# A ten-place row ring, paid for by loading the final norm's weights per tile

## The edit

The buffer kept for the final norm's weights is dropped and the row ring gets a tenth place. The weights are now loaded for each of the 8 tiles, as a broadcast of the one row to 128 partitions, 512 KB in the destination each time, into a buffer that is idle at that place: `t2` for the first six tiles, a part of `KV` for the seventh, `px` for the eighth, whose copy the decode tokens use too. New waits: SyncE waits for the end of the tile's query projection (`uq`) before it issues the load, VectorE waits for the load before the last product, and ScalarE waits for that product before it writes `t2` again.

```diff
--- before.py
+++ after.py
@@ -116,7 +116,7 @@
     O_RV = O_RQ + 2 * RH * RDK
     O_RG = O_RV + RH * RDV
     O_GA = O_RG + RH * RDV
-    RING = 9
+    RING = 10
 
 
     w_in, w_uq, w_oa, w_ob, w_out, w_q = (a[n][0] for n in ("w_in", "w_uq", "w_oa", "w_ob", "w_out", "peer_w_q"))
@@ -163,7 +163,6 @@
 
 
         ident = sb("ident", P)
-        final_gain = sb("final_gain", D)
         kv_gain = sb("kv_gain", KVL)
         attn_gain_t = sb("attn_gain_t", KC)
         q_gain_t = sb("q_gain_t", QC)
@@ -343,6 +342,7 @@
         fd = Link(sem("front_steps"))
         pdl = Link(sem("expert_steps"))
         gain_in = signal("gain_in", 16)
+        final_gain_in = signal("final_gain_in", 16)
         row_in = [sem(f"row_arrived{i}") for i in range(RING)]
         u_used = signal("u_used", P)
 
@@ -486,6 +486,9 @@
                 sp.dma_start(maskb[:, 0:(t + 1) * P], const["mask"][:, (T - 1 - t) * P:T * P]).then_inc(mask_in.sem, 16)
             sp_blocks(sp, t, "uq")
 
+            if 2 <= t < T:
+                sp.wait_ge(w_used, used_through(t, "uq", NU - 1))
+                sp_final_gain(sp, t - 2)
             krope_ready.wait(sp, t)
             if sample:
                 sp.dma_start(out["ckv_s"].rearrange("l b s c -> (l b s) c"), z[0:NB, O_CKV:O_KR]).then_inc(ckv_stored, 16)
@@ -509,6 +512,15 @@
                 sp_rope(sp, t + 1)
                 sp_blocks(sp, t + 1, "linA")
 
+        def final_gain(t):
+
+            return t2 if t < T - 2 else KV[:, 7 * D:8 * D] if t == T - 2 else px[:, :]
+
+        def sp_final_gain(sp, t):
+
+            sp.dma_start(final_gain(t), a["final_norm_g"].rearrange("(a d) -> a d", a=1).broadcast_to([P, D])
+                         ).then_inc(final_gain_in.sem, 16)
+
         def sp_store_y(sp, t, n=P):
 
             y_ready.wait(sp, t)
@@ -539,6 +551,7 @@
         def sp_sample(sp):
 
             pv_done.wait(sp, T - 1)
+            sp_final_gain(sp, T - 2)
 
             def load_state(b):
                 sp.dma_start(s_state_buf(b).rearrange("p (h e) -> p h e", h=RH),
@@ -571,6 +584,8 @@
                     load_state(b + 2)
                 for c in range(NCH):
                     if c * NB // NCH == b:
+                        if c == 7:
+                            y_ready.wait(sp, T - 2)
                         load_pages(c)
                 s_state_new.wait(sp, b)
                 sp.dma_start(out["ret_s"][0][b:b + 1].rearrange("o h d e -> d (o h) e"),
@@ -604,6 +619,8 @@
                 sp_front(sp, t)
             sp_front(sp, T, sample=True)
 
+            u_used.wait(sp, T - 1)
+            sp_final_gain(sp, T - 1)
             DJ.wait_drained(sp, T - 1, "stateU")
             sp.dma_start(out["ret_p"][0, 0].rearrange("h d e -> d h e"),
                          state[:, :].rearrange("p (h e) -> p h e", h=RH)).then_inc(state_out, 16)
@@ -1153,6 +1170,8 @@
                 act_into(z, i * BW, b, BW, t, ACT.Tanh, 0.5)
                 act_into(z, D + i * BW, b, BW, t).then_inc(J.drained, 1)
                 yield "rg"
+            if 2 <= t < T:
+                y_ready.wait(act, t - 2)
             for i in range(2):
                 act_gained(act, J, tj, "bT", i, t2, ret_gain_t)
             for i in range(2):
@@ -1960,7 +1979,7 @@
                 V.tensor_tensor_reduce(out=bank[3 + 4 * c], in0=y[:, h], in1=y[:, h], scale=1.0, scalar=0.0, op0=ALU.mult,
                                        op1=ALU.add, accum_out=fin[:, c:c + 1]).then_inc(sums_read.sem, 1)
             sums_read.wait(dve, t)
-            dve_final_norm(dve, pdl, y, P)
+            dve_final_norm(dve, pdl, y, P, t)
 
         def dve_experts_sample(dve):
             link = pdl
@@ -1992,13 +2011,14 @@
                 link.mark(V.tensor_tensor_reduce(out=bank[4 + c][0:NB, :], in0=y[0:NB, h], in1=y[0:NB, h], scale=1.0, scalar=0.0,
                                                  op0=ALU.mult, op1=ALU.add, accum_out=fin[0:NB, c:c + 1]))
             link.join(dve)
-            dve_final_norm(dve, link, y, NB)
-
-        def dve_final_norm(dve, link, y, n):
+            dve_final_norm(dve, link, y, NB, T)
+
+        def dve_final_norm(dve, link, y, n, t):
             link(dve, V.tensor_tensor(fin[0:n, 0:1], fin[0:n, 0:1], fin[0:n, 1:2], ALU.add))
             link(dve, V.tensor_scalar(fin[0:n, 0:1], fin[0:n, 0:1], 1.0 / D, EPS, ALU.mult, ALU.add))
             r = rsqrt(dve, link, fin[0:n, 0:1], 1, fin[0:n, 2:4])
-            V.scalar_tensor_tensor(out=y[0:n, :], in0=y[0:n, :], scalar=r, in1=final_gain[0:n, :], op0=ALU.mult,
+            final_gain_in.wait(dve, min(t, T - 1))
+            V.scalar_tensor_tensor(out=y[0:n, :], in0=y[0:n, :], scalar=r, in1=final_gain(t)[0:n, :], op0=ALU.mult,
                                    op1=ALU.mult).then_inc(y_ready.sem, 1)
 
         def dve_commit(dve, t):
@@ -2031,7 +2051,6 @@
             for dst, src in ((decay_t[:, :], const["decay"]), (q_decay[:, :], const["q_decay"]),
                              (k_decay[:, :], const["k_decay"]), (iota16[:, :], const["iota16"]), (diag8[:, :], const["diag8"]),
                              (ret_eye[:, :], const["ret_eye"]),
-                             (final_gain[:, :], a["final_norm_g"].rearrange("(a d) -> a d", a=1).broadcast_to([P, D])),
                              (kv_gain[:, :], a["kv_norm_g"].broadcast_to([P, KVL])),
                              (uk[:, :].rearrange("p (k c) -> p k c", k=2), a["w_uk"][0].rearrange("(k p) h n -> p k (h n)", p=P)),
                              (uv[:, :].rearrange("p (k c) -> p k c", k=2), a["w_uv"][0].rearrange("(k p) h n -> p k (h n)", p=P)),
@@ -2096,7 +2115,7 @@
 PAGE_SLOTS = 16
 CORNER = ((0, 1, 16, 0), (1, 3, 8, 16), (4, 4, 4, 40), (8, 8, 1, 56))
 NCAND = 64
-CONST_LOADS = 12
+CONST_LOADS = 11
 VECTOR_TURNS = ((0, 7), (47, 51), (63, 64))
 LAG = 20
```

## The program it belongs to

```python
def rms_norm(x, g):
    y = x * rsqrt(mean(x * x, axis=-1) + EPS)
    return y * g
...
# attention (MLA) and retention, merged by gates, are added to the residual hp first
def peer(xn, w_q, sub_keys, expert_u, expert_v):      # 128 tokens at a time
    ...                                               # eid (128, 8, 16), g (128, 8, 16): chosen experts, weights
    act = gelu(einsum('thkd,td->thk', expert_u[eid], tb))
    return einsum('thk,thkd->td', g * act, expert_v[eid])
hp = hp + peer(rms_norm(hp, ffn_norm_g), ...)
y_prompt = rms_norm(hp, final_norm_g)
y_sample = rms_norm(hs, final_norm_g)
```

## The kernel as it stood

| | before |
|---|---|
| median of 3 runs | 4234.29 us (4226.73 to 4238.33) |
| profiled execution, its time | 4236.88 us |
| profiled execution, its span | 4235.1 us |
| PE (TensorE) busy | 3267.6 us, 77% |
| DVE (VectorE) busy | 2704.7 us, 64% |
| POOL (GpSimd) busy | 2505.0 us, 59% |
| ACT (ScalarE) busy | 696.4 us, 16% |
| moved by DMA | 1551.40 MB, mean 366 GB/s |
| DMA queue of the row gathers (q0) | 1082.26 MB, 66.0% of 16 engines' span |
| DMA queue q1 | 455.50 MB, 29.8% |

### One profiled run, no edit

One profiled execution on the slowest core, in us unless ns is written; L12 is line 12 of the kernel. 1 busy time (PEld: TensorE's weight loads), 2 busy tenths in 40 slices (PEclk: granted clock), 3 DMA queues, 4 the chain that ended last, 5 costly groups with the idle time before them and its releaser, 6 DMA issues.

```text
span 4235.1 us, 45848 instructions
## 1 busy us (share of the span) xinstructions
PE 3267.6 (77%) x14597; PEld 1581.6 (37%) x14597; DVE 2704.7 (64%) x6168; ACT 696.4 (16%) x2141; POOL 2505.0 (59%) x2069
## 2 busy tenths in 40 slices
PE   7877777877788777877787778877787766799854
PEld 3333233433343233433343334423343323466522
DVE  2157568755776578756876577757775686666534
ACT  2112111210121011211121012201121111111111
POOL 0006667676667666666767666766667666545442
PEclk9988989999999999999999999999999977899977
DMA  5668999999999999999999999999999999999895
GB/s 187 217 228 333 403 390 393 386 400 399 398 384 398 402 390 389 390 403 400 390 385 403 393 397 382 398 402 398 386 383 399 398 396 339 339 344 350 309 387 183
DMA packets 607714, 1551.40 MB, mean 366 GB/s; under 512 B 92242, under 2 KB 149211, under 8 KB 607475
## 3 DMA queue, kind: packets, MB, share of 16 engines
q0 software_dynamic: 297216, 1082.26, 66.0%
q1 hardware_dynamic: 273314, 455.50, 29.8%
q10 hardware_dynamic: 36946, 10.72, 1.1%
HBM read 1538.12 MB, written 10.13 MB: 366 GB/s over the span
## 4 chain that ended last, share of the span: by engine, by line
PE 38%; DMA 28%; DVE 12%; POOL 10%; issue 6%; ACT 4%; ACTq 1%; SPq 0%; POOLq 0%; DVEq 0%
DMA rows<-in_peer_v_dram,pe_id 16%; PE PS L1056 14%; PE PS L707 13%; POOL rows L625 10%; DMA rows<-in_peer_u_dram,pe_id 5%; DMA wbuf<-in_w_in_dram 3%; DVE rows L1917 3%; PE PS L973 3%; DMA wbuf<-in_w_out_dram 2%; PE PS L685 2%; DMA wbuf<-in_peer_w_q_dram 1%; PE PS L811 1%; PE PS L831 1%; DVE xr L1943 1%; PE PS L748 1%
## 5 line engine op out<-in xcount | busy, mean ns | idle before, releaser
L625 POOL DMA_INDIRECT rows<-in_peer_u_dram,pe_id x1024 | 1263.4, 1234 | 995.4 <-PE PS L1056 442.4
L1056 PE MATMUL PS<-rows,diags 128*128 128x512 f32 x2496 | 1358.2, 675 | 580.9 <-DMA rows<-in_peer_v_dram,pe_id 378.2
L625 POOL DMA_INDIRECT rows<-in_peer_v_dram,pe_id x1024 | 1222.4, 1194 | 659.5 <-DVE dots L1917 348.2
L1917 DVE CUSTOM_DVE_ANT_0 rows<-rows,px 128x1024 f32<-128x1024 f32 x1024 | 1244.3, 1224 | 561.7 <-DMA rows<-in_peer_u_dram,pe_id 557.9
L707 PE MATMUL PS<-wbuf,xt 128*128 128x512 f32 (+1 forms) x2048 | 928.7, 596 | 51.4 <-DMA wbuf<-in_w_in_dram 37.7
L1056 PEld LDWEIGHTS PS<-rows,diags 128*128 128x128 f32 x2496 | 474.7, 207 | 1230.0 <-issue 844.9
L1943 DVE SCALAR_TENSOR_TENSOR xr<-rows,gcoef,xr 128x1024 f32<-128x1024 f32 x400 | 513.2, 1283 | 164.6 <-issue 151.3
L707 PEld LDWEIGHTS PS<-wbuf,xt 128*128 128x128 f32 x2048 | 400.5, 201 | 572.9 <-issue 460.4
L707 PE MATMUL PS<-wbuf,wide 128*128 128x512 f32 (+1 forms) x736 | 339.6, 603 | 31.8 <-ACT wide L1124 14.3
L2023 ACT ACTIVATE diags<-ident,gcoef 128x128 f32<-128x128 f32 x624 | 221.9, 397 | 93.8 <-issue 60.3
L707 PEld LDWEIGHTS PS<-wbuf,wide 128*128 128x128 f32 x736 | 144.0, 200 | 211.2 <-issue 163.8
(11 more groups left out here) (347 smaller groups left out, 2470.8 us busy)
## 6 DMA issues: line engine op xcount, KB each, us to landing
wbuf<-in_w_in_dram SPq DMA_DIRECT2D x396, 512.0 KB
wbuf<-in_peer_w_q_dram SPq DMA_DIRECT2D x144, 512.0 KB
wbuf<-in_w_ob_dram SPq DMA_DIRECT2D x72, 512.0 KB
wbuf<-in_w_out_dram SPq DMA_DIRECT2D x72, 512.0 KB
wbuf<-in_w_oa_dram SPq DMA_DIRECT2D x36, 512.0 KB
rows<-in_peer_u_dram,pe_id POOLq DMA_INDIRECT x1028, 5.4
rows<-in_peer_v_dram,pe_id POOLq DMA_INDIRECT x1024
KV<-in_cache_ckv_dram SPq DMA_DIRECT2D x128, 128.0 KB
```

Source lines behind the costliest of these rows:

```text
L625: pool.indirect_dma_start(row_slot(kind, n), None, a["peer_u" if kind == "u" else "peer_v"][0], bass.IndirectOffsetOnAxis(ap=pe_id[t % 2][ ...
L1056: last = nc.tensor.matmul(bank[3 + 4 * c], diag(n), row_slot("v", n)[:, c * 512:(c + 1) * 512], start=start, stop=stop)
L1917: V.tensor_tensor_reduce(out=row, in0=row, in1=px[:, :], scale=1.0, scalar=0.0, op0=ALU.mult, op1=ALU.add, accum_out=dots[:, at_:at_ + 1]) ...
```

## Forecast, written ahead of the run

The prediction took the DMA engines to bound the kernel around the change. From 4234 us it added 9 for the loads and took off 27 for the tenth place, giving about 4217 us, range 4185 to 4248.

## On the chip

The edit hardly moved the run time (-0.27%).

The changed kernel takes 4219.29 us (median of 14 runs, 4209.23 to 4228.46) against 4231.11 us for the kernel before (14 runs): ratio 0.9973, 95% interval 0.9962 to 0.9983. That is 11.8 us faster between the medians. The profiled execution took 4221.51 us, its span 4219.7 us.

A forecast was written before the change was run, and what follows sets the result against it.

The forecast's parts named there:

- The main cause, and what bounds the kernel: In tiles 2 to 7: the DMA engines bound the kernel at 409 GB/s, so added bytes cost time.
- the deepest of the three: In the tile examined: the 10 us stretch at 298 GB/s, said to lose 2.7 us against 409 GB/s.
- The tenth place: In the DMA dips: one more row under way at each, about 3.9 us a tile, times seven tiles 27 us.
- three dips: In one tile: 10 us stretches at 298, 334 and 330 GB/s, losing 6.4 us together, from rows read late.
- The price of the loads: Six loads in saturated tiles, two in the decode stage: 1.3 us each, counted as seven, plus 9 us.
- The held weight blocks: At the gain load's wait: the next weight blocks are held back, at little cost, as TensorE rarely waits for weights.
- The sum: Whole kernel: 4234 plus 9 for the loads minus 27 for the tenth place, about 4217 us.
- the likelier outcome: Whole kernel: the changed kernel is faster by more than 0.3%, chance 0.48.
- The slower end: In the dips: the tenth place only makes rows land later, loads paid in full, about 4250 us; slower had chance 0.17.
- The decode stage: In the decode stage: TensorE is 25 us of 25 busy, so a deeper ring gives nothing there.

## Review

### Why the prediction came out nearly right

**The main cause, and what bounds the kernel: right.** The prediction said that the DMA engines are full in the tiles, so that bytes are time, and that a tenth place pays only where the rate dips. The runs show both. Outside dips the rate is 402.7 to 403.0 GB/s with eight, nine and ten places alike, so more places do not make the DMA faster. What changes is the time lost below that rate between 400 and 3400 us: 123.6 us with eight places, 71.3 with nine, 50.7 with ten. With the loads per tile in all three, the times are 4310.72, 4245.4 and 4219.29 us. GpSimd's waits for a free place in that stretch fall with them, from 584.5 to 554.1 to 512.8 us. So the kernel became faster because the tenth place, worth 23 us of the whole time, took back dips (20.6 us of them between 400 and 3400 us), while seven more loads took part of it away. That a dip comes from rows read late was argued from VectorE's 9.4 to 9.8 us of 10 busy there. In the deepest of the three, from 2030 to 2040 us of the kernel before at 298 GB/s, GpSimd waited 3.7 us for VectorE to free a place, which agrees; no run changed VectorE's work.

```profile
POOL rows L625 <- DVE dots L1917: 3.7, 1, 3.7
```

The Trainium skill, page "Perfetto Trace Analysis", section "Optimization Strategy", says that a gap repeating on the engine that should be saturated can mean too few buffers for what comes next. The shortfall that shrinks with every place agrees with it. The Trainium skill, page "Perfetto Trace Analysis", section "Roofline", says that a core active alone is bounded by its 16 DMA engines, at about 435 GB/s together. In these traces the rate of 403 GB/s, which no ring depth raised, was the ceiling that counted.

**The tenth place: right in kind, its size partly by luck.** Forecast were 3.9 us a tile, 27 us in all. Going from nine to ten places with the loads in both gave 23 us, from the two ratios to the kernel before (1.0027 and 0.9973). Ten places with the loads left out stood 26 us under the kernel before. In the traces the seven fronts after the first took 3218.2 us with nine places and the loads and 3193.3 us with ten, 3.6 us a tile. The working behind the number, one row's 1.3 us at each of three dips that lose 6.4 us a tile, is not shown dip by dip. By the shortfall of 71.3 us in 3000 us, the kernel before lost 10.9 us in a tile of 458 us, more than those three dips hold, and the tenth place took back 3.1 of them. Single dips do not say which: the one near 2030 us was at 298 GB/s before and 352 after, but at 373 with nine places and the loads; the one near 2180 us was at 330, 409 and 375; the long one, in which VectorE works on the choice of experts, was no better after (334 at its lowest before, 307 after, 294 with nine places and the loads). That the mean over the tiles came out near three rows' worth is luck as far as these runs show.

**The price of the loads: low, if anything.** Forecast were seven loads' worth of bytes, 9 us. With nine places, the loads with their waits cost 11 us (6 to 17); with ten places, leaving them out gave 14 us. The interval of the first still holds the bytes alone: 3.67 MB at 403 GB/s are 9.1 us. In the traces with nine places the seven fronts, which hold six of the loads, took 8.2 us longer with them (3218.2 against 3210.0), 1.4 us a load, and the mean rate is 394 GB/s with and without the loads, so they lengthen the run about as plain bytes do. The held weight blocks, which the prediction called cheap, came to 3 us when SyncE's wait alone was put back, within what the runs can tell from nothing; but in the one trace of that kernel the seven fronts took 3193.9 us, against 3181.6 without the wait, in executions 4.5 us above and 5.3 us below their medians. How the price at ten places divides between bytes and waits stays open.

**The sum.** Forecast: 9 - 27, about -17 us, 4217 us. Measured: 11 - 23, -12 us, 4219.29 us. Both terms were off to the same side, by 2 and 4 us. That the time itself came within 2.3 us of the forecast is in part luck, as the kernel before took 4231.11 us beside it and not the 4234 us from which the sum starts. The gain, 0.27%, lies within 0.3%, which had the chance of 0.35, and not in the likelier outcome. The slower end, 4250 us with rows merely landing later, did not come: single rows in the chain of waits took as long to land or longer (17.5 us at a long link, 15.6 us before), and yet GpSimd waited 38 us less for free places over 3000 us.

**The decode stage: not contradicted.** A deeper ring was to give nothing where TensorE is busy all the time. The lead of the changed kernel was 18.9 us when the last prompt tile's front ended and 15.4 us at the end. The stretch between took 731.0 us against 727.5 before; with the loads in all it took 734.4 us with eight places, 722.9 with nine and 731.0 with ten. That is no order by depth, so no gain from the tenth place shows there, but it is one execution of each.

What stays open: the front of tile 1 gained 6.2 us, with ten places and no load in it. In the trace with nine places and the loads it gained 2.8 us, and with ten places and no loads 3.7 us, so a part of the 6.2 may not be the tenth place's; it was not isolated.

### What to carry to other kernels

When DMA runs at the same rate outside dips whatever the buffering, count the shortfall below that rate, in short windows, before adding a buffer: it is an estimate of the most that depth can win (71.3 us in 3000 here, of which one place took 20.6). Sum it over many tiles: one dip and one 450 us stretch both misled here, and between two single traces a difference of ten us is within the spread. Space for a buffer can be bought by loading a seldom used constant again into memory that is idle at that moment. On the full DMA of this kernel the price was about its bytes, broadcast copies counted in full (3.67 MB for seven loads); it pays while a place is worth more than that.

### What was not expected

From eight to nine places the ring gained 61 us, from nine to ten 23 us, both by the ratios to the kernel before and with the same loads. A place may thus lose value fast, but eight and ten are even and nine is odd, and what that does by itself was not measured.

A tenth place that removes three tenths of the shortfall hardly shows in GpSimd's waits for free places in one stretch of 450 us (56.0 us for TensorE and 24.2 for VectorE before, 53.1 and 23.5 after). Over 3000 us it does: from 384.1 and 166.7 us to 374.8 and 138.0, 38 us less, most of it in the waits for VectorE. The shorter stretch was too short to show it.
